# A pooling and attention layer on 8 cores: the front with joint transfers, whole products and reordered scores, pooling and output projection

### Which function is being tuned?

```python
h = rms_norm(x, norm1_g)                       # x: 1024 tokens x 1024
u, q, k, v = split(h @ w_in)                   # 512 | 512 | 128 | 128
# a: for each of 4 groups of 128 channels, window w in (2, 4, 8, 16):
pooled = trailing_mean(u_g, w) - u_g
a = (pooled @ pool_w_g) * pool_scale
# b: 8 query heads, 2 key heads of 64, chunks of 64, window 128
s = rms_norm(q) @ rms_norm(k).T / 8 - slope * dist
b = softmax with sink (s) @ v
x = x + concat(a, b) @ w_out
x = x + square(relu(rms_norm(x, norm2_g) @ w_up)) @ w_down     # d_ff 4096
```

### Which lines change?

x and the K and V columns of w_in arrive in four joint transfers (with the small columns in the first), the tables in one. All of w_in is multiplied unsplit; all of w_out is split, in pieces of 0.5 MB instead of 1 MB. The halo of u is computed for 32 tokens instead of 64: eight strips of 32 columns each, a strip for each 128 rows of w_in, in four groups of 32 output partitions; the summing over the groups is left to the product with `band_halo`. ScalarE and VectorE square and sum x. The scores come after all four P pieces; pooling and mixing use two banks each and stand ahead of the probabilities' transposes, which with the attention products are placed inside the output projection. The first four MLP pieces are split in two parts each.

```diff
-KEY_VALUE = [("K", j, 0, BANK) for j in range(4)]
-PIECES = KEY_VALUE[0:2] + [("Q", j, 0, 2 * BANK) for j in range(4)] + KEY_VALUE[2:4]
+T_DIST, T_RATE, T_HALO = 0, 2 * P, 3 * P
+T_MAP = T_HALO + GROUPS * HALO
+N_TABLES = T_MAP + GROUPS * P
+REACH = 32
+STRIPS = P // REACH
+COLS_PAD = -(-N_COLS // 16) * 16
+X_W, KV_W = 2 * KEYS, 2 * 2 * P
+JOINT = X_W + KV_W
+JOINT_AT = [0] + [P * (COLS_PAD + (j + 1) * JOINT) for j in range(KT // 2)]
+PIECES = [("Q", j, 0, 2 * BANK) for j in range(4)]
 PIECES += [("P", j, 0, 2 * BANK) for j in range(4)]
-PIECES += [("O", half, dh, 4 * BANK) for dh in range(2) for half in (1, 0)]
+PIECES += [("O", 2 * half + j, dh, 2 * BANK) for half in range(2) for dh in range(2) for j in range(2)]
...
+WHOLE = {i for i, p in enumerate(PIECES) if p[0] in "QP"}
+def parts(i):
+    if i in WHOLE:
+        return 0
+    return 2 if FIRST_MLP <= i < FIRST_MLP + 4 else 1
...
-            with_quarter = {AT["K", 0, 0]: 0, AT["K", 1, 0]: 1, AT["Q", 1, 0]: 2, AT["Q", 2, 0]: 3}
-            for i in range(AT["P", 3, 0] + 1):
-                if i in with_quarter:
-                    j = with_quarter[i]
-                    sp.dma_start(xT[:, 2 * j:2 * j + 2, :], xT_d[j]).then_inc(xT_in[j], 16)
-                load_piece(i)
-            sp.dma_start(dist, dist_d).then_inc(dist_in, 16)
-            sp.dma_start(rate, rate_d).then_inc(rate_in, 16)
+            def load_joint(j):
+                src = front_d[JOINT_AT[j]:JOINT_AT[j + 1]].rearrange("(p n) -> p n", p=P)
+                sp.dma_start(front[:, j, :] if j else joints[:, 0:COLS_PAD + JOINT], src).then_inc(front_in[j], 16)
+            for j in range(KT // 2):
+                load_joint(j)
+            for j in range(4):
+                load_piece(AT["Q", j, 0])
+            load_piece(AT["P", 0, 0])
+            load_piece(AT["P", 1, 0])
+            sp.dma_start(tables, tables_d).then_inc(tables_in, 16)
             load_piece(AT["O", 0, 0])
-            load_piece(AT["O", 1, 0])
-            sp.dma_start(band_halo, band_halo_d).then_inc(band_halo_in, 16)
-            sp.dma_start(pool_map, pool_map_d).then_inc(pool_map_in, 16)
+            load_piece(AT["P", 2, 0])
+            load_piece(AT["P", 3, 0])
...
-            for j in range(2):
-                pool.wait_ge(xT_in[j], 16)
-            nc.gpsimd.tensor_tensor(out=x_sq[:, 0:4, :], in0=xT[:, 0:4, :], in1=xT[:, 0:4, :],
-                                    op=ALU.mult).then_inc(x_sq_ready, 1)
-            for n, k in enumerate((4, 2, 1)):
-                pool.wait_ge(x_sq_ready, 2)
-                if n:
-                    pool.wait_ge(x_sq_sum, n)
-                nc.gpsimd.tensor_tensor(out=x_sq[:, 0:k, :], in0=x_sq[:, 0:k, :], in1=x_sq[:, k:2 * k, :],
-                                        op=ALU.add).then_inc(x_sq_sum, 1)
...
-            x_high(0)
-            square_x()
-            x_high(1)
-            halo_high()
-            high_part(5)
-            high_part(6)
-            high_part(7)
-            high_part(8)
+            O = AT["O", 0, 0]
+            sc.wait_ge(pool_set, 3)
+            nc.scalar.activation(first_exp, minus_half, ACT.Exp).then_inc(act_set, 1)
+            square_x(0)
+            square_x(1)
+            square_k()
+            copy_values()
             square_q()
-            high_part(9)
-            high_part(10)
-            square_k()
-            high_part(11)
             scale_distances()
-            copy_values()
+            high(O)
+            copy_kT()
             copy_qT()
-            copy_kT()
-            high_part(13)
+            high(O + 1)
+            copy_u_halo()
+            high(O + 2)
+            copy_u_own()
+            high(O + 3)
             exponentials(0)
+            a_high()
             exponentials(1)
-            copy_u()
             copy_pT(0)
+            high(O + 4)
             copy_pT(1)
-            high_part(14)
+            high(O + 5)
             copy_b()
             b_high()
-            a_high()
-            high_part(15)
-            high_part(16)
-            high_part(17)
-            high_part(18)
+            high(O + 6)
+            high(O + 7)
...
+            def sum_x_squares():
+                dve.wait_ge(x_sq_ready, 2)
+                for n, k in enumerate((4, 2)):
+                    if n:
+                        dve.wait_ge(x_sq_sum, n)
+                    nc.vector.tensor_tensor(out=x_sq[:, 0:k, :], in0=x_sq[:, 0:k, :], in1=x_sq[:, k:2 * k, :],
+                                            op=ALU.add).then_inc(x_sq_sum, 1)
+                dve.wait_ge(x_sq_sum, 2)
+                even, odd = (x_sq[:, k:k + 1, CHUNK - REACH:CHUNK].to_broadcast([P, STRIPS, REACH]) for k in range(2))
+                nc.vector.tensor_tensor(out=x_sq_reach.rearrange("p (s t) -> p s t", s=STRIPS), in0=even, in1=odd,
+                                        op=ALU.add).then_inc(x_sq_sum, 1)
+                nc.vector.tensor_tensor(out=x_sq_all, in0=x_sq[:, 0, :], in1=x_sq[:, 1, :],
+                                        op=ALU.add).then_inc(x_sq_sum, 1)
...
-            low_part(6)
-            low_part(7)
+            sum_x_squares()
             input_variance()
-            low_part(8)
+            key_sums()
+            key_norm()
             query_sums()
-            low_part(9)
-            key_sums()
             query_norm()
-            key_norm()
-            low_part(10)
-            low_part(11)
+            low(O)
+            low(O + 1)
+            low(O + 2)
             softmax_head(0)
             softmax_head(1)
+            copy_pooled()
+            a_low()
             softmax_tail(0)
             softmax_tail(1)
-            low_part(13)
-            copy_pooled()
-            low_part(14)
+            low(O + 3)
+            low(O + 4)
+            low(O + 5)
             b_low()
-            a_low()
-            low_part(15)
-            low_part(16)
+            low(O + 6)
+            low(O + 7)
...
+                pe.wait_ge(x_gained, j + 1)
                 for n in range(2):
                     k = 2 * j + n
+                    kv_w = front[:, j, X_W + n * 2 * P:X_W + (n + 1) * 2 * P]
                     for c in range(2):
-                        out, tokens = bank[KV_B[c]][:, 0:2 * P], slice(c * CHUNK, c * CHUNK + P)
-                        if i in WHOLE:
-                            last = nc.tensor.matmul(out, x_gain[:, k, tokens], raw_of(i)[:, n * 2 * P:(n + 1) * 2 * P],
-                                                    start=k == 0, stop=k == KT - 1)
-                        else:
-                            last = passes(out, x_hi[:, k, tokens], x_lo[:, k, tokens], hi[:, n, :], lo[:, n, :],
-                                          k == 0, k == KT - 1)
-                last.then_inc(w_used, 1)
-            def project_u(j, between=None):
+                        last = nc.tensor.matmul(bank[KV_B[c]][:, 0:2 * P], x_gain[:, k, c * CHUNK:c * CHUNK + P], kv_w,
+                                                start=k == 0, stop=k == KT - 1)
+                if j == 3:
+                    last.then_inc(kv_done, 1)
...
+            def project_halo(h):
+                for strip in range(STRIPS):
+                    k = STRIPS * h + strip
+                    i = AT["P", k // 2, 0]
+                    if strip % 2 == 0:
+                        piece_here(i)
+                    rows = slice(strip * REACH, (strip + 1) * REACH)
+                    last = nc.tensor.matmul(bank[UH_B][rows, :], x_gain[:, k, CHUNK - REACH:CHUNK],
+                                            raw_of(i)[:, half_cols(k % 2)], start=h == 0, stop=h == 1)
+                return last
...
+                    out = bank[POOLED_B[g // 2]][:, g % 2 * P:(g % 2 + 1) * P]
+                    nc.tensor.matmul(out, u_own[:, cs], band[:, g, :], start=True, stop=False)
+                    last = nc.tensor.matmul(out[:, 0:HALO], u_halo[:, cs], band_halo[:, g, :], start=False, stop=True)
+                    if g % 2:
+                        last.then_inc(pooled_done, 1)
...
+                    i = AT["O", k // 2, dh]
+                    if n % 2 == 0:
+                        weights_ready(i)
+                        if half:
+                            pe.wait_ge(b_lo, 1 + n // 2)
+                    if not half:
+                        pe.wait_ge(a_lo, n + 1)
+                    hi, lo = blocks(i, BANK)
+                    last = passes(bank[X1_B[dh]], abT_hi[:, k, :], abT_lo[:, k, :], hi[:, n % 2, :], lo[:, n % 2, :],
+                                  k == 0, k == KT - 1)
+                    if n % 2:
+                        last.then_inc(w_used, 1)
...
             warm_up(WARM)
             pe.wait_ge(pool_set, 5)
-            project_kv(0)
-            project_kv(1)
-            for j in range(3):
-                project_q(j)
+            for j in range(KT // 2):
+                project_kv(j)
+            project_q(0)
             sum_squares()
+            project_q(1)
```

(107 more changed lines are left out.)

212 lines of the change are left out of this document (82 added, 130 removed).

### What does the profiler show before the change?

How to read it: one execution, slowest core, us unless ns; L and a number is a source line. 1 busy time by engine, 2 the same in 40 slices (tenths; PEclk the granted TensorE clock), 3 DMA queues, 4 the chain that set the end, 5 groups by cost and what they waited for, 6 DMA issues and landing times.

```text
span 151.2 us, 2172 instructions; the slowest of 8 cores (149.6 to 151.2 us)
## 1 busy us (share of the span) xinstructions
PE 142.0 (94%) x658; PEld 111.8 (74%) x658; DVE 113.9 (75%) x109; ACT 104.4 (69%) x124; POOL 23.8 (16%) x32
## 2 busy tenths in 40 slices
PE   5977599999899999999999999999999999999992
PEld 1552179878675888888888888888888888888892
DVE  0125996377988998996899959959959778974971
ACT  0055626787979975959998697697697679666700
POOL 4042923698000000740000000000000000000000
PEclk9999955999999999999999999999999999999999
DMA  3799999999999999999999999999999999994003
GB/s 117 169 317 324 325 353 341 321 351 322 350 349 345 295 327 340 343 332 336 351 347 340 343 347 351 340 358 325 343 343 343 345 322 346 321 288 184 0 14 125
DMA packets 9370, 45.46 MB, mean 301 GB/s; under 512 B 1296, under 2 KB 2320, under 8 KB 5264
## 3 DMA queue, kind: packets, MB, share of 16 engines
q1 hardware_dynamic: 9216, 45.32, 89.5%
q10 hardware_dynamic: 144, 0.02, 0.1%
HBM read 44.81 MB, written 0.52 MB: 300 GB/s over the span
## 4 chain that ended last, share of the span: by engine, by line
PE 82%; DMA 6%; POOL 3%; DVE 2%; SPq 2%; ACT 2%; issue 1%; DVEq 0%; POOLq 0%; ACTq 0%
PE bank L691 23%; PE bank L693 23%; PE bank L692 23%; DMA xT_s<-xT 6%; POOL x_sq L291 3%; PE bank L885 2%; PE bank L848 2%; SPq L239 1%; ACT scores L400 1%; PE bank L805 1%; SPq L246 1%; DVE scores L585 1%; PE bank L784 1%; PE bank L814 1%; PE bank L929 1%
## 5 line engine op out<-in xcount | busy, mean ns | idle before, releaser
L497 DVE TENSOR_TENSOR low<-raw,high 128x2048 fp32r<-128x2048 f32 (+2 forms) x46 | 87.1, 1926 | 12.6 <-ACT high L331 12.6
L331 ACT ACTIVATE high<-raw 128x2048 fp32r<-128x2048 f32 (+2 forms) x46 | 72.3, 1614 | 5.4 <-DMA raw<-w 5.4
L691 PE MATMUL bank<-high,hT_hi 128*128 128x512 f32 (+1 forms) x68 | 25.7, 378 | 0.0
L691 PE MATMUL bank<-high,x1T_hi 128*128 128x512 f32 x64 | 25.7, 402 | 0.0
L693 PE MATMUL bank<-high,hT_lo 128*128 128x512 f32 (+1 forms) x68 | 25.6, 377 | 0.0
L692 PE MATMUL bank<-low,hT_hi 128*128 128x512 f32 (+1 forms) x68 | 25.6, 377 | 0.0
L693 PE MATMUL bank<-high,x1T_lo 128*128 128x512 f32 x64 | 25.0, 391 | 0.0
L692 PE MATMUL bank<-low,x1T_hi 128*128 128x512 f32 x64 | 25.0, 390 | 0.0
L692 PEld LDWEIGHTS bank<-low,hT_hi 128*128 128x128 f32 x68 | 12.8, 188 | 2.4
L691 PEld LDWEIGHTS bank<-high,hT_hi 128*128 128x128 f32 x68 | 12.8, 188 | 2.3
L693 PEld LDWEIGHTS bank<-high,hT_lo 128*128 128x128 f32 x68 | 12.8, 188 | 2.3
(11 more groups left out here) (113 smaller groups left out, 169.5 us busy)
## 6 DMA issues: line engine op xcount, KB each, us to landing
raw<-w SPq DMA_DIRECT2D x32, 1024.0 KB, 13.4
raw<-w SPq DMA_DIRECT2D x16, 512.0 KB, 10.6
raw<-w SPq DMA_DIRECT2D x4, 256.0 KB, 7.9
xT_s<-xT SPq DMA_DIRECT2D x4, 192.0 KB, 6.5
x_tok<-x SPq DMA_DIRECT2D x1, 512.0 KB, 13.5
pool_map_s<-pool_map SPq DMA_DIRECT2D x1, 256.0 KB, 12.9
y<-x SPq DMA_DIRECT2D x1, 256.0 KB, 2.3
y<-x SPq DMA_DIRECT2D x2, 128.0 KB, 1.9
```

Source lines behind the costliest of these rows:

```text
L331: nc.scalar.activation(hi_of(i), raw_of(i), ACT.Copy).then_inc(w_hi, 1)
L497: nc.vector.tensor_tensor(out=lo_of(i), in0=raw_of(i), in1=hi_of(i).bitcast(F32), op=ALU.subtract).then_inc(w_lo, 1)
L691: nc.tensor.matmul(out, a_hi, b_hi, start=first, stop=False)
```

### How fast was the old version?

| | |
|---|---|
| time, median of 2 runs | 161.65 us (153.03 and 170.26) |
| the profiled execution | 153.03 us, span 151.2 us |
| spans of the 8 cores | 149.6 to 151.2 us, granted clock 0.977 to 1.0 |
| busy PE, DVE, ACT, POOL | 142.0, 113.9, 104.4, 23.8 us |
| DMA | 45.46 MB, mean 301 GB/s |
| PE in the chain that ended last | 82% |
| DMA xT_s<-xT, POOL x_sq in that chain | 6%, 3% |

### What was expected?

TensorE alone was to set the end once the MLP starts. Stretches along TensorE put the scores at 33.4 us and the MLP's start at 53.4, 3.3 earlier than 56.71, giving 149.6 us against 153.03, range 146.5 to 154.0.

### What happened to the run time?

Change in run time: +4.7%.

The change made the kernel slower: 1.047 times the time before, 95% interval 1.041 to 1.054; the profiled execution took 160.8 us against 153.03. I had forecast 149.6 us with a range of 146.5 to 154.0.

A forecast was written before the change was run, and what follows sets the result against it.

The forecast's parts named there:

- its allowance for waits: In the output projection: waits for the probabilities, b and its low part, 2 us in all.
- the stretch of pooling: Between scores and output projection: pooling, mixing and their copies take 4.5 us.
- nothing changes inside the MLP: From the MLP's first product TensorE is busy without a gap, so front gains move the end one for one.
- The sum up to the scores: TensorE's work from the first joint near 7 us, added up so that the scores end near 33.4 us.
- its term for K: At the front: sixteen K products of half width take 6.9 us.
- The halo strips: Before the scores: eight strips fill four column groups and overlap, taking 2.4 us.
- The stretch of P, halo and scores: The stretch from 27.25 to 38.81 us before the change was to lose most.
- The clock: At the front: the half clock after the squares' wait, 0.50 over 20 to 25 us, goes, about 3 us gained.
- The forecast's other side: Strips do not overlap (+4.5 us), waits before and inside O halve the clock (+3 us): about 157 us; slower 0.13.
- The room of up to 6 us: At the end: transfers stop near 138 us, some 6 us before they would hold up the last pieces.

The follow-up runs named there:

- the mended order: Changed kernel with the old order from the scores on, x1 early, and a's first w_out pieces no longer split before the k_T and q_T copies: 152.5 us on full-clock cores.

### Why was the prediction wrong?

The forecast of 149.6 us (measured: 160.8) was a sum along TensorE, and each of its stretches can be set beside the profiled execution. Core 7 was the slowest; core 0 lost no clock. Full-clock cores are those with a mean granted clock above 0.95.

| stretch | forecast | core 7 | core 0 |
|---|---|---|---|
| first product starts, us | 7.0 | 7.4 | 5.4 |
| scores done, us | 33.4 | 36.5 | 32.8 |
| pooling, mixing and copies | 4.5 | 4.7 | 4.7 |
| output projection with transposes, attention and waits | 15.5 | 18.9 | 18.9 |
| MLP starts, us | 53.4 | 60.1 | 56.3 |
| from there to the end | 94.5, as before | 99.0 | 97.4 |

**The main cause of the loss** is that TensorE has nothing to do while other engines turn the scores, the pooled values, a, b and x1 around. On core 0 it waited 6.5 us behind the scores: 1.3 for the pooling band, 0.3 for the pooled copy, 0.9 and 1.0 for the low parts of a and b, 1.0 for the first half of x1 and its low part, and 2.0 for the second half of x1. Before the change it waited 0.5 us there. In the old order each turnaround has TensorE's work over it: two pieces of P products over the softmax, the attention products over the pooled copy, the product with b over the splitting of a. The change had put these products elsewhere. With the order of the work from the scores on put back, x1 added early, the first pieces for b unsplit, and joint transfers, whole products of w_in and strips kept, core 0 waited 1.6 us behind the scores instead of 6.5, its MLP started 5.1 us earlier (51.2 against 56.3 us), and full-clock cores took 152.5 us in the mean, against 156.1 in the changed kernel and 150.7 before. That is 3.6 of the 5.4 us lost, 1.5 by x1's place alone and 2.1 by the order.

**The step of the forecast that failed** is its allowance for waits: 2 us in the output projection, for the probabilities, b and its low part, and none in the MLP. Core 0 shows no wait for the probabilities, and 1.0 us for b's low part; the waits for a's low part and for x1, 3.9 us there, had no term at all. The 1.6 us for the band and the pooled copy lie in the stretch of pooling, which came out near its 4.5 all the same. In the output projection the waits were 2.9 us instead of 2, and transposes and attention about 3.4 instead of 2.5, read from the starts of the rows; the other 1.6 us of that stretch's overrun are slower passes behind each change of work and pauses too short for a row.

**That nothing changes inside the MLP** was assumed too: what the front gains was to move the end one for one. On core 7 this cost 4.5 us. 2.0 of these are the wait for the second half of x1, which lies behind the MLP's first six passes, because VectorE was given two parts of the weights to split ahead of that addition. Half clock behind it took some 1.5 more (an estimate from 0.69 over 5 us), and the last 1.0 stays open. With that one call moved up the kernel was 1.5 us faster on full-clock cores; its ratio was 1.033 instead of 1.047, with intervals that overlap. The Trainium skill, on its page "Perfetto Trace Analysis", section "Optimization Strategies", says that when the matmul engine waits for other engines, those that block it are the ones to improve; here the measured gain came from one call's order, with no engine made faster.

**The sum up to the scores** was nearly right on core 0 and 3.1 us short on core 7, by its term for K. Forecast were 6.9 us for K's sixteen products; they took 8.4 us on core 0 and 10.15 on core 7, because their records came 4 to a microsecond for 2.6 us on core 0 and 5.5 on core 7, and 6 or 7 after that. The six whole Q products after the sums took 5.40 us, 0.90 each, where 0.87 was forecast from a row of four in 3.63 us, which is 0.91. The halo strips were expected to overlap, and did: four products of 512 columns took 1.06 us, where four unsplit products of full width in a row had taken 3.6. The Trainium skill, on its page "TensorE: Matmul & The Clock Gate", section "Why this matters for your kernels", says that narrow products whose outputs lie in different groups of 32 partitions run at the same time, and this trace agrees with 1.06 us for four. The stretch of P, halo and scores was said to lose most: it took 11.5 us (25.0 to 36.5 us), where it had taken 11.6. And 3.3 us off 153.03 gives 149.7, not 149.6.

**The clock.** Forecast: the half clock at 20 to 25 us goes, about 3 us gained. It went, and came back behind the new waits: 0.50 over 40 to 45 us on core 1, 0.69 over 65 to 70 us on core 7. The forecast's other side had named this, with half clock behind waits in the output projection and 157 us, but joined it to strips that do not overlap, which did not happen.

**The room of up to 6 us** behind an earlier MLP, before the transfers would set the end, was wrong too. With the old order back, the MLP started 3.0 us earlier in the mean than before the change, close to the 3.3 forecast, and full-clock cores still ended 1.8 us later (152.5 against 150.7). Their transfers of weights had lost 1.5 to 4.4 us on the way in pauses between 28 and 58 us and ended at 138 to 143 us instead of near 138. The forecast took the room from where transfers had ended before and did not ask whether they would still end there. The trace before gave a hint: on core 1 the MLP started 3.1 us earlier than on core 0 (53.6 and 56.7 us), and it ended only 1.6 us earlier, with ScalarE waiting 12.2 us for weights instead of 2.8.

Two guesses made after the result failed as well. Building the bands earlier only moved 1.3 us of waiting from GpSimd to VectorE (1.54 us instead of 0.33 behind pooling) and left the time where it was. A longer warm-up (13 matmuls instead of 8) brought nothing on cores near 0.82 (175.2 us against 174.8); on full-clock cores it was not measured.

### What carries over to other kernels?

A sum of busy times per engine cannot price a new order. For each product that waits for another engine's result, write down what TensorE has to do in between, and where nothing stands there, add the whole turnaround (here 0.3 to 2.0 us each), and then look whether the clock falls behind it. When calls of several engines are moved, look at each engine's list: one addition behind two weight splits cost 1.5 us. Take the room behind an early start from the cores that already start early. Before promising that an earlier start reaches the end, check that the transfers keep flowing while the front runs.

### What did the runs show of the hardware?

After a pause of 1.05 to 2.13 us between warm-up and first product, on cores 1, 3, 4 and 7 of the changed kernel, whole products of 256 columns came at 4 records a microsecond for 4 to 5.5 us, and then at 6 or 7, while the granted clock read 1.00 throughout. Core 1, windows of 1 us on TensorE:

```profile
10.00:11.00 1.00, 1.00 (x4) 1.00 0.94 244
11.00:12.00 1.00, 1.00 (x6) 1.00 1.00 329
```

On core 0 of the kernel with x1 added early, behind a pause of 2.2 us, the same rate stood beside a granted clock of 0.50:

```profile
10.00:11.00 1.00, 1.00 (x4) 0.50 1.02 304
```

So the same half rate can stand in the records with the clock's line at 0.50 or at 1.00, and the rate of the records is what shows it. The pause alone does not decide: core 0 of the changed kernel had the half rate for 2.6 us with no pause, and in the mended order a core that fell to 0.82 at 10 us had a pause of 1.5 us and 6 or 7 records a microsecond right behind it.

The granted clock near 0.82 came on pairs of cores too. In one execution of the mended order cores 4 and 5 had 0.824 and 0.825, and cores 6 and 7 of the same die 0.998 and 1.000.

The first joint transfer of 472 KB had landed, by the start of the product with the gain, at 4.5 to 6.7 us depending on the core, where the first quarter of x before had landed at 3.9 to 4.8.
